# A decoder layer on one core: the load of the next head's v weights is issued before the AT stores

## The edit

In the body of the sync queue, the wait for the v projection and the load of the next head's v weights, which came after the read-back of the diagonal blocks, now come before the two AT stores. Nothing else differs, and the last head, which has no next one, issues what it did.

```diff
@@ -530,14 +530,13 @@
                         load(1, i + 1)
                         sp.wait_ge(z_proj, i * 3 + 3)
                         load(3, i + 1)
+                        sp.wait_ge(v_proj, i * 3 + 3)
+                        load(2, i + 1)
                     for g in range(2):
                         sp.wait_ge(ats, i * 8 + g * 4 + 4)
                         sp.dma_start(image(c.at_s, g), v4(AT[g][:])).then_inc(at_out, 16)
                     sp.wait_ge(at_out, i * 32 + 32)
                     sp.dma_start(Ab[:], diagonal(c.at_s)).then_inc(blocks_in, 16)
-                    if nxt:
-                        sp.wait_ge(v_proj, i * 3 + 3)
-                        load(2, i + 1)
                     sp.wait_ge(solved, i + 1)
                     sp.dma_start(diagonal(c.y_s), Yb[:]).then_inc(y_out, 16)
                     sp.dma_start(diagonal(c.yt_s), YbT[:]).then_inc(y_out, 16)
```

## The computation

```python
def token_mixer(h, past, w_in, ...):
    proj = h @ w_in
    q_a, k_a, v_a, z_a, a_a, b_a, ... = jnp.split(proj, splits, axis=-1)
    qkv, new_conv = causal_conv(jnp.concatenate([q_a, k_a, v_a], axis=-1), conv_buf, conv_w)
    q, k, v = jnp.split(jax.nn.silu(qkv), [GDN_QK_WIDTH, 2 * GDN_QK_WIDTH], axis=-1)
    ...
    o_a, S = gated_delta_rule(q, k, v, g, beta, S0)
    o_a = rmsnorm(o_a, gdn_norm) * jax.nn.silu(z_a)
```

## The kernel as it stood

| | us |
|---|---|
| median of 3 runs | 2533.13 |
| lowest and highest | 2529.35, 2536.01 |
| the profiled execution: its time | 2533.13 |
| the profiled execution: its span | 2531.4 |
| TensorE busy | 2231.0 (88%) |
| VectorE busy | 1536.2 (61%) |
| ScalarE busy | 1141.4 (45%) |
| GpSimd busy | 368.9 (15%) |

### Profiler output for the unedited kernel

One profiled execution on the slowest core, in us unless ns is written; L12 is line 12 of the kernel. 1 busy time (PEld: TensorE's weight loads), 2 busy tenths in 40 slices (PEclk: granted clock), 3 DMA queues, 4 the chain that ended last, 5 costly groups with the idle time before them and its releaser, 6 DMA issues. The chain is left out here.

```text
span 2531.4 us, 35779 instructions
## 1 busy us (share of the span) xinstructions
PE 2231.0 (88%) x13120; PEld 1940.8 (77%) x13121; DVE 1536.2 (61%) x2042; ACT 1141.4 (45%) x1614; POOL 368.9 (15%) x391
## 2 busy tenths in 40 slices
PE   4689999999998689899789999969669999999990
PEld 2388888888988476788589999958558888888870
DVE  2355665665665423366644545446568989899885
ACT  3233344343244220344443334333247777777874
POOL 1002211220220212222300000020011111111103
PEclk8799999999999785899989999989779999999995
DMA  8510221121120223700155555553379999999966
GB/s 342 186 43 23 67 61 43 36 70 38 33 70 19 59 52 90 241 18 4 39 168 146 150 145 148 152 186 117 116 265 390 408 402 405 405 400 408 403 245 237
DMA packets 310883, 432.17 MB, mean 171 GB/s; under 512 B 57698, under 2 KB 251730, under 8 KB 290755
## 3 DMA queue, kind: packets, MB, share of 16 engines
q1 hardware_dynamic: 289788, 369.53, 42.0%
q0 software_dynamic: 11296, 39.46, 4.2%
q10 hardware_dynamic: 9720, 22.11, 2.2%
HBM read 375.98 MB, written 57.10 MB: 171 GB/s over the span
## 5 line engine op out<-in xcount | busy, mean ns | idle before, releaser
L2646 DVE TENSOR_TENSOR ex_w_r<-ex_w,ex_wh 128x2048 fp32r<-128x2048 f32 x198 | 447.1, 2286 | 61.7 <-ACT ex_wh L2588 61.5
L2588 ACT ACTIVATE ex_wh<-ex_w 128x2048 fp32r<-128x2048 f32 x198 | 379.1, 1917 | 120.3 <-PE ex_up L2543 41.4
L2016 DVE TENSOR_TENSOR mg_w_r<-mg_w,mg_wh 128x1024 fp32r<-128x1024 f32 x94 | 115.0, 1225 | 132.5 <-ACT mg_wh L1978 132.5
L1978 ACT ACTIVATE mg_wh<-mg_w 128x1024 fp32r<-128x1024 f32 x94 | 99.5, 1059 | 174.9 <-DVE mg_out L2041 91.8
L895 PE MATMUL gd_ps<-hh,gd_wh 128*128 128x352 f32 x368 | 122.8, 334 | 10.7 <-ACT preS L615 10.7
L1965 PE MATMUL mg_psum<-hh,mg_wh 128*128 128x352 f32 x384 | 125.2, 326 | 1.7 <-PEq L1729 1.7
L1965 PE MATMUL mg_psum<-hh,mg_w_r 128*128 128x352 f32 x384 | 124.7, 325 | 0.0
L1965 PE MATMUL mg_psum<-hT_r,mg_wh 128*128 128x352 f32 x384 | 124.3, 324 | 0.0
L1965 PE MATMUL mg_psum<-mg_xh,mg_wh 128*128 128x352 f32 x384 | 124.0, 323 | 0.0
L1965 PE MATMUL mg_psum<-mg_xh,mg_w_r 128*128 128x352 f32 x384 | 123.6, 322 | 0.0
L895 PE MATMUL gd_ps<-hh,gd_w_r 128*128 128x352 f32 x368 | 118.2, 321 | 0.0
(11 more groups left out here) (636 smaller groups left out, 5981.1 us busy)
## 6 DMA issues: line engine op xcount, KB each, us to landing
ex_w<-in_w_gate_dram SPq DMA_DIRECT2D x66, 1024.0 KB, 7.9
ex_w<-in_w_up_dram SPq DMA_DIRECT2D x66, 1024.0 KB, 7.5
ex_w<-in_w_down_dram SPq DMA_DIRECT2D x66, 1024.0 KB, 8.5
ada_w<-in_w_ada_dram SPq DMA_DIRECT2D x24, 1024.0 KB, 15.7
mg_w<-in_w_in_dram SPq DMA_DIRECT2D x48, 512.0 KB, 3.7
expert_out_scratch<-ex_y ACTq DMA_DIRECT2D x33, 512.0 KB, 7.7
gd_w<-in_w_in_dram SPq DMA_DIRECT2D x32, 512.0 KB, 4.6
mg_w<-in_w_br_gdn_dram SPq DMA_DIRECT2D x24, 512.0 KB, 3.7
```

The costliest lines, as they stand in the source:

```text
L1978: nc.scalar.activation(wh[q][:], wl[q][:], ACT.Copy).then_inc(w_high, 1)
L2016: nc.vector.tensor_tensor(wl_r[q][:], wl[q][:], wh[q][:].bitcast(F32), ALU.subtract).then_inc(w_low, 1)
L2588: nc.scalar.activation(wh[at][:], wl[b][u][:], ACT.Copy).then_inc(w_high, 1)
L2646: nc.vector.tensor_tensor(wl_r[b][u][:], wl[b][u][:], wh[at][:].bitcast(F32), ALU.subtract).then_inc(w_low, 1)
```

## A guess before measuring

The prediction took each head as a serial chain from AT stores through read-back and solve to TensorE's products with Y. A 4 us delay in seven heads added 28 us to 2533 us, giving 2561 us, range 2548 to 2575 us.

## On the chip

Run time went up by 1.5%.

The changed kernel takes 2572.91 us (median of 4 runs, 2561.04 to 2577.12) where the kernel before takes 2533.09 us (median of 4): 1.0154 times as long, with a 95% interval of 1.0132 to 1.0176, or 39.8 us more. The profiled execution of the changed kernel took 2577.91 us, with a span of 2576.2 us.

What follows compares the result with a forecast made beforehand.

Steps and rivals of the forecast that it cites:

- on the path with little slack: Between AT stores and VectorE's solve: only 1.35 us is slack, so further delay of the solve reaches TensorE nearly in full.
- the end of the v projection: In the head shown, ScalarE's evacuation stops idling at about 361.9 us, 5.3 us after the first AT store was issued.
- share the queue with the load: On the sync queue, AT stores share with a 512 KB load, landing at 364.6 to 368.7 us; 367 us taken.
- the 3.1 us assumed: Read-back of AT's diagonal blocks: it adds 3.1 us after the stores land, before VectorE's solve can begin.
- The sum of these: VectorE's solve begins at about 370.1 instead of 366.1 us: 4 us per head, 28 us over seven heads.
- the delay was the whole sum: For the whole kernel, the solve's delay in seven heads was the only cost counted: 28 us, giving 2561 us.
- The sum's own upper bound: AT stores wait out the whole 512 KB load: 5.7 us per head, 40 us over seven heads.
- The rival: Stores overlap the load and TensorE's later projections absorb the remaining shift: time stays 2533 us; chance within 0.3% is 0.07.

## Looking back

### Why the prediction was right in direction and too small in size

The forecast was 28 us more, or 2561 us, with a range of 2548 to 2575 us; measured were 2572.91 us, 39.8 us more. The main cause: the stores of AT in seven heads are held back until the v projection ends, and then also stand behind a 512 KB load, so that VectorE's solve of the diagonal blocks, which had slack of only about 1.4 us, starts 4.4 us late and TensorE waits for its result. This is some 31 us; the lower clock that TensorE is granted behind its longer wait adds some 7 us. The waits of VectorE for the diagonal blocks show the delay, over all heads: none before the change, 15.8 us with the wait alone moved ahead of the stores, 1.0 us with an extra load alone ahead of them, and in the changed kernel

```profile
  DVE gd_Tb L777: 31.6, 7
```

4.5 us in each of seven heads. The ratios say the same: the wait alone made the kernel 1.0103 times as long, the load alone 1.0008, both 1.0154.

- The prediction took the stores to be on the path with little slack. Right: it read a slack of 1.35 us from one head, and the stretch from the read-back of the blocks to the store of the solved ones shrank by 1.36 us on average when the slack was used up.
- It read the end of the v projection from ScalarE's evacuation and put it 5.3 us behind the first store. The order is right, the distance is that of an untypical head: its clock had fallen ahead of the stores (0.63 on the mean from 353 to 356 us), and in the heads where it had not, the distance was 4.4 us. There the first store moved from 14.23 to 19.24 us behind the previous head's output store, by 5.0 us: 4.4 us to the evacuation and 0.6 us behind it. The sum does not hang on the distance, as it counts from the evacuation.
- It let the stores share the queue with the load and took them to land 5.1 us after the projection. Nearly right: a store behind the load takes 4.4 us to land (median of the seven heads, 2.3 us before), and the read-back, which waits for the stores, is issued 5.6 to 6.1 us behind the start of the evacuation; in return it lands in 2.7 us (median) instead of the 3.1 us assumed. The Trainium skill, in "DMA: Bandwidth & Descriptors", section "Queues, rings and completion order", says that each DMA engine takes up a ring's descriptors in order; the trace agrees with that, with 2.3 us becoming 4.4 us behind a load on the same queue, though a mere sharing of the bandwidth could lengthen the time too.
- The sum of these, 4 us a head or 28 us, was the delay of the solve. In heads at full clock up to there it measured 4.4 us (30.26 to 34.70 us from the previous head's output store to the store of the solved blocks), or 31 us in seven: the term was sized well.
- The step that failed is that the delay was the whole sum. The prediction had no term for TensorE's clock. TensorE now idles about 5 us in each head, the granted clock falls to 0.50, and the first products with Y run at half the speed: eight of them took 2.07 us, where they took 1.15 us. The part of a head behind the solve grew by 0.99 us, and the heads as a whole by 1.0 us beyond the delay of the solve (5.40 less 4.4), 7 us in seven heads. This is net of what the clock cost before, when it fell behind a shorter wait in two of the six heads compared. With extra products, whose results nobody reads, through the idle time the clock stayed at 1.00 there, the part of a head behind the solve became 1.8 us shorter, and the kernel took 1.0103 times as long as before instead of 1.0154. The Trainium skill, in "TensorE: Matmul & The Clock Gate", section "Part 1: The HAM clock gate", describes a clock that has two levels and drops to half when the array idles; the trace agrees, with 0.50 and 1.00. The remaining 2 us or so are within what separates single executions, and no run here assigns them.
- That the range held the result is in part luck. The sum's own upper bound, 40 us, was the case in which the stores wait the whole load out; the measured 39.8 us come near it through the clock, which the sum left out.
- The rival, that TensorE's later projections absorb the shift, fell: TensorE's waits for YT, the transposed result of the solve, rose from 14.3 to 38.5 us in the seven heads.

### What to carry to other kernels

A queue that issues in order passes on every wait in it, so before moving a load to an earlier place ask what it waits for and what then stands behind it. Here the wait alone cost some 26 us and an extra 512 KB load alone in front of the stores nothing that could be measured, but both together cost 39.8 us. Each was cheaper alone, partly because the first delay used up the slack, and partly because the load delayed the read-back by 1.0 us where the stores went out one by one, and by 2.8 us where the wait had put both right behind it. A transfer delay that makes TensorE idle has a second price, the slower clock in the work behind it; read it from the granted clock of the stretch that follows the wait, in the kernel before as well as in the changed one.

### What the runs showed of the hardware beyond that

The clock's drops move. With TensorE's idle time of 5 us in the changed kernel filled with extra products, the granted clock no longer fell behind it, but it fell in five heads of six in an earlier stretch, where TensorE idles 1.9 us for VectorE in every head and where it had fallen in two of six, before the change as after it. In the changed kernel and in the filled one, each of these drops made the stretch from the previous head's output store to the first store of AT about 1.6 us longer (20.9 instead of 19.25 us). Why the earlier stretch was hit more often was not tested.
